# Retention front end: decay tables of head 0 between the modulation dots, scale weights in four transfers, first two blocks tile by tile

### What does this kernel compute?

```python
m_lat = jnp.split(cond_lat @ ada_w[i] + ada_b[i], 6, axis=-1)      # shift, scale, gates
m_ctx = jnp.split(cond_ctx @ ada_w[i] + ada_b[i], 6, axis=-1)
a_lat = h_lat * (1 + m_lat[1]) + m_lat[0]
a_ctx = h_ctx * (1 + m_ctx[1]) + m_ctx[0]
q, k, v, g = split(a @ w_in)        # for the latent and for the context tokens
# two scans with decay exp(log_gamma) per head and direction, 4 heads;
# the kernel writes them as scores times tables exp(log_gamma * distance)
h_lat = layer_norm(DEEPNORM_ALPHA * h_lat + m_lat[2] * y_lat, ...)
```

### Which lines change?

The distances of both halves of head 0's tables are loaded once at the start, into places of their own in `scores`, which is not yet in use. VectorE interleaves the steps of these tables with the eight dot pairs, and computes the decays after the first pair instead of before it. `scale_w` comes in four transfers of 1 MB instead of two of 2 MB. TensorE takes the first two blocks' latent products together, tile by tile, once `w_lo` of the second block is there, and then both context products. GpSimd multiplies `h` by alpha only after head 0's rotations. `small` moves to the top of the memory, so that tables and scratch don't overlap.

```diff
+SCALE_PARTS = 4
...
+    top = nc.sbuf_usable_end // 32 * 32 - 4 * 96
+    small = Map(nc, top, nc.sbuf_usable_end).sb("small", [P, 96])
+    keep = Map(nc, (nc.sbuf_base + 31) // 32 * 32, top)
...
+    def decay_places(h, x):
+
+        half = WIDE // 2
+        return [t[:, 0:half] for t in ((scores[:, 2 * x, :], scores[:, 2 * x + 1, :]) if h == 0 else (tmp[:, 0, :], tmp[:, 1, :]))]
...
+        def first_blocks(keys, ready):
+
+            numbers = [sched.number[(*key, LAT)] for key in keys]
+            places = [(banks[n % NLIN][:, :], sched.products[n][1] % NSPLIT) for n in numbers]
+            T.wait_ge(s["w_used"], sched.item_of(sched.products[numbers[-1]][1]) + 1)
+            for k in range(KD):
+                T.wait_ge(*ready(LAT)(k))
+                for o, slot in places:
+                    hi, lo = (t[:, slot, k * P:(k + 1) * P] for t in (w_hi, w_lo))
+                    matmul(o, hi, X[LAT][0][:, k, :], start=k == 0, stop=False)
+                    matmul(o, hi, X[LAT][1][:, k, :], start=False, stop=False)
+                    mm = matmul(o, lo, X[LAT][0][:, k, :], start=False, stop=k == KD - 1)
+                    if k == KD - 1:
+                        mm.then_inc(s["product"], 1)
+            bg.drain()
+            for key in keys:
+                product((*key, CTX), X[CTX], ready(CTX))
...
-                T.wait_ge(s[f"loaded_scale_w{b * 2 // KD}"], 16)
+                T.wait_ge(s[f"loaded_scale_w{b * SCALE_PARTS // KD}"], 16)
...
-                        linear_late([(name, h, 0), (name, h, 1)], X, x_ready("mod"))
+                        first_blocks([(name, h, 0), (name, h, 1)], x_ready("mod"))
...
-        for i in range(2):
-            blocks = slice(i * KD // 2, (i + 1) * KD // 2)
+        for i in range(SCALE_PARTS):
+            blocks = slice(i * KD // SCALE_PARTS, (i + 1) * KD // SCALE_PARTS)
             nc.scalar.dma_start(scale_w[:, blocks, :], w["ada_scale_0"][blocks].rearrange("b p k -> p b k")).then_inc(s[f"loaded_scale_w{i}"], 16)
...
                 V.wait_ge(s["roped"], 4 * h)
-                V.wait_ge(s["near_made"], t)
-                V.wait_ge(s["loaded_dist"], 16 * (t + 1))
+                if h:
+                    V.wait_ge(s["near_made"], t)
+                V.wait_ge(s["loaded_dist"], 16 * (t + 1) if h else 32)
...
-            decays()
-            for _ in range(KD):
+            tables = decay_tables(0)
+            for b in range(KD):
                 use_item()
-            at_once(decay_tables(0))
+                if b == 0:
+                    decays()
+                next(tables, None)
+            at_once(tables)
             finish_chunk(0, 1, banks[4][:, 0:2 * KD].rearrange("p (k g) -> p k g", g=2), s["scales"], 1)
             use_item()
-            at_once(modulate(LAT, (s["near_made"], 2)))
+            at_once(modulate(LAT))
...
         def modulate(g):
-            def begin(k):
+            for k in range(KD):
                 h = H[g][:, k, :]
                 G.wait_ge(s["modulated"], X_BASE["mod", g] + k + 1)
                 tensor_scalar(h, h, ALPHA, 1.0, ALU.mult, ALU.mult).then_inc(s["h_scaled"], 1)
-
-            return one_apart(KD, begin, lambda k: None)
...
             at_once(decay_tables(0))
-            at_once(modulate(LAT))
-            bg.append(modulate(CTX))
             for h in range(RET_HEADS):
...
                     rotate(name, h, 2 * h + i)
+                if h == 0:
+                    for g in BOTH:
+                        modulate(g)
...
+        for x in range(2):
+            dma(decay_places(0, x)[0], w["dist"][:, x * (WIDE // 2):(x + 1) * (WIDE // 2)]).then_inc(s["loaded_dist"], 16)
         for dst, src in zip(rope, (a["cos"], a["sin"])):
             dma(dst[:, :], src).then_inc(s["loaded_rope"], 16)
         retention()
```

More of the change, by code:

```diff
@@ L292, in ev @@
         return s[f"{by}_evicted"], n
-    keep = Map(nc, (nc.sbuf_base + 31) // 32 * 32, nc.sbuf_usable_end)
+    top = nc.sbuf_usable_end // 32 * 32 - 4 * 96
+    small = Map(nc, top, nc.sbuf_usable_end).sb("small", [P, 96])
+    keep = Map(nc, (nc.sbuf_base + 31) // 32 * 32, top)
     h_lat = keep.sb("h_lat", [P, KD, NLAT])
@@ L318, in program @@
     log_gamma = keep.sb("log_gamma", [P, 8])
-    small = keep.sb("small", [P, 96])
     PHASE, END = keep.at, keep.end // 32 * 32
@@ L1075, in decay_tables @@
                 n = min(half, NLAT + P - c0)
-                d, e1, e2, fo = tmp[:, 0, 0:half], tmp[:, 1, 0:half], near[:, c0:c0 + half], far[:, c0:c0 + n]
+                (d, e1), e2, fo = decay_places(h, x), near[:, c0:c0 + half], far[:, c0:c0 + n]
                 yield
@@ L1082, in decay_tables @@
                 activation(e2, e2, ACT.Exp, scale=neg_lg[:, 4 + h:5 + h]).then_inc(s["decayed"], 1)
-                A.wait_ge(s["loaded_dist"], 16 * (t + 1))
+                A.wait_ge(s["loaded_dist"], 16 * (t + 1) if h else 32)
                 A.wait_ge(s["ret_scored"], 8 * h)
@@ L2085, in decay_tables @@
                 t = 2 * h + x
[L2086 to L2089, removed]
+                (d, e1), e2 = decay_places(h, x), near[:, c0:c0 + half]
+                if h:
+                    G.wait_ge(s["roped"], 4 * h)
+                    G.wait_ge(s["near_made"], t)
+                    dma(d, w["dist"][:, c0:c0 + half]).then_inc(s["loaded_dist"], 16)
                 yield
```

### What did one profiled run look like?

How to read it: one execution, slowest core, us unless ns; L and a number is a source line. 1 busy time by engine, 2 the same in 40 slices (tenths; PEclk the granted TensorE clock), 3 DMA queues, 4 the chain that set the end, 5 groups by cost and what they waited for, 6 DMA issues and landing times.

```text
span 3167.1 us, 36992 instructions
## 1 busy us (share of the span) xinstructions
PE 3004.4 (95%) x15120; PEld 2402.9 (76%) x15120; DVE 1458.0 (46%) x2164; ACT 1013.2 (32%) x1653; POOL 307.7 (10%) x395
## 2 busy tenths in 40 slices
PE   6999999998899999979999899998988999999998
PEld 5878788785688888868877578885766678778886
DVE  6547242324655554245555433335554544343333
ACT  2232222222521221245554422223463432232222
POOL 2011010102400000042330200002000000000000
PEclk9999999999899999999999999999998999999999
DMA  6324121111243432111111234322221123323331
GB/s 227 110 75 147 61 63 50 40 50 51 86 123 129 131 122 87 58 54 56 52 56 44 75 126 126 99 87 69 75 67 55 61 85 96 100 84 94 100 94 67
DMA packets 82233, 271.98 MB, mean 86 GB/s; under 512 B 11407, under 2 KB 14777, under 8 KB 81408
## 3 DMA queue, kind: packets, MB, share of 16 engines
q1 hardware_dynamic: 73296, 248.55, 25.3%
q0 software_dynamic: 7280, 16.68, 1.7%
q10 hardware_dynamic: 1488, 4.38, 0.3%
HBM read 267.36 MB, written 8.95 MB: 87 GB/s over the span
## 4 chain that ended last, share of the span: by engine, by line
PE 84%; DVE 7%; ACT 6%; DMA 1%; issue 1%; POOL 1%; ACTq 0%; DVEq 0%
PE bank L575 25%; PE bank L576 24%; PE bank L578 21%; PE bank L580 3%; PE bank L688 3%; PE bank L766 2%; PE bank L621 2%; PE bank L756 1%; PE bank L662 1%; PE bank L663 1%; DVE x_lat_lo L1483 1%; DVE small L1750 1%; ACT w_hi L958 1%; PE bank L784 1%; DVE dot_out L1438 1%
## 5 line engine op out<-in xcount | busy, mean ns | idle before, releaser
L575 PE MATMUL bank<-x_lat_hi,w_hi 128*128 128x512 f32 x2128 | 872.2, 410 | 49.8 <-DVE x_lat_lo L1483 38.2
L576 PE MATMUL bank<-x_lat_lo,w_hi 128*128 128x512 f32 x2128 | 838.4, 394 | 0.0
L1427 DVE TENSOR_TENSOR w_lo<-w_raw,w_hi 128x1024 fp32r<-128x1024 f32 (+3 forms) x410 | 479.9, 1171 | 633.6 <-ACT w_hi L958 632.4
L578 PE MATMUL bank<-x_lat_hi,w_lo 128*128 128x512 f32 x1862 | 734.0, 394 | 0.0
L958 ACT ACTIVATE w_hi<-w_raw 128x1024 fp32r<-128x1024 f32 (+3 forms) x410 | 400.9, 979 | 517.7 <-PE bank L580 454.4
L575 PEld LDWEIGHTS bank<-x_lat_hi,w_hi 128*128 128x128 f32 x2128 | 404.4, 190 | 180.4 <-issue 68.5
L576 PEld LDWEIGHTS bank<-x_lat_lo,w_hi 128*128 128x128 f32 x2128 | 405.8, 191 | 77.8 <-issue 4.3
L578 PEld LDWEIGHTS bank<-x_lat_hi,w_lo 128*128 128x128 f32 x1862 | 354.2, 190 | 77.6
L575 PE MATMUL bank<-x_ctx_hi,w_hi 128*128 128x256 f32 x864 | 255.4, 296 | 4.4 <-DVE x_ctx_lo L1483 2.0
L576 PE MATMUL bank<-x_ctx_lo,w_hi 128*128 128x256 f32 x864 | 245.2, 284 | 0.0
L1438 DVE CUSTOM_DVE_ANT_0 dot_out<-w_raw,cond 128x1024 bf16<-128x1024 f32 x176 | 221.2, 1257 | 10.1 <-DMA w_raw<-in_ada 6.4
(11 more groups left out here) (330 smaller groups left out, 3967.7 us busy)
## 6 DMA issues: line engine op xcount, KB each, us to landing
w_raw<-in_w SPq DMA_DIRECT2D x180, 512.0 KB, 3.5
w_raw<-in_ada SPq DMA_DIRECT2D x88, 512.0 KB, 4.4
w_raw<-in_in SPq DMA_DIRECT2D x62, 512.0 KB, 3.5
w_raw<-in_ret_in SPq DMA_DIRECT2D x48, 512.0 KB, 3.5
w_raw<-in_na_qkv SPq DMA_DIRECT2D x24, 512.0 KB, 3.6
w_raw<-in_w SPq DMA_DIRECT2D x24, 384.0 KB, 2.9
w_raw<-in_ret_out SPq DMA_DIRECT2D x32, 256.0 KB, 2.5
scale_w<-in_ada_scale ACTq DMA_DIRECT2D x2, 2048.0 KB, 20.2
```

Source lines behind the costliest of these rows:

```text
L575: matmul(o, hi, x[0][:, k, :], start=k == 0, stop=False)
L576: matmul(o, hi, x[1][:, k, :], start=False, stop=False)
L578: matmul(o, lo, x[0][:, k, :], start=False, stop=False)
L1427: tensor_tensor(w_lo[:, slot, 0:n], w_raw[:, i % NRAW, 0:n], w_hi[:, slot, 0:n].bitcast(F32), ALU.subtract).then_inc(s["w_used"], 1)
```

### How fast was the old version?

| | |
|---|---|
| median of 3 runs | 3167.96 us (3167.64 to 3169.79) |
| the profiled execution's own time | 3168.34 us |
| its span in the profile | 3167.1 us |
| mean granted TensorE clock | 0.982 of full speed |
| TensorE matmul busy | 3004.4 us (95%) |
| VectorE busy | 1458.0 us (46%) |
| ScalarE busy | 1013.2 us (32%) |
| GpSimd busy | 307.7 us (10%) |
| chain that ended last | PE 84%, DVE 7%, ACT 6%, DMA 1% |

### What happened to the run time?

The kernel needs nearly the same time, 0.41% less.

The changed kernel takes 3155.32 us (median of 5 runs, 3154.55 to 3155.95) against 3167.96 us before: a ratio of 0.9959 with a 95% interval of 0.9944 to 0.9974, so 12.6 us faster.

The account below looks back on a forecast made before the run. The third block's start on TensorE was taken as the bound: modulation near 41.6 us, plus 13.4 us, plus 18.6 us of products, gives 73.6 against 81.16 us, 7.5 us less: 3160.4 us, range 3157.0 to 3164.6 us.

Parts of the forecast that it names:

- the third block of weights on TensorE would start 7.5 us sooner: Start of the third block's latent product on TensorE: near 73.6 us instead of 81.16 us, the whole predicted gain.
- that nothing changes after the third block: From about 81 us on TensorE runs nearly without a gap, so only the third block's start counts; no gain taken behind it.
- the front end: The work ahead of the third block's start; predicted to end near 73.6 us instead of 81.16 us.
- The scales: TensorE's scale matmuls, 27.47 us: a half-size first transfer lets them start about 5 us sooner and end near 40 us.
- The dots and tables: VectorE before the modulation: table steps fill gaps of the dots, some 1.4 us remain, done at about 40.0 us.
- TensorE's slow start: The first two latent products take about 1.9 us beyond 5.47 us each, as TensorE starts slowly after idling.
- From modulation to the end of the second `w_lo`: Stretch from modulation's start near 41.6 us to 55.0 us: 13.4 us instead of 14.68 us, without GpSimd scaling h beside it.
- The two context products: TensorE's last work before the third block: two products at 2.87 us each, 5.74 us together.
- The later scaling of `h`: About 12 us of GpSimd beside VectorE's head 0 work, falling into slack; slower only if it stalls TensorE, near 3175 us.
- both blocks wait for the second `w_lo`: Given back: the first block no longer runs during the modulation; both latent products start only at 55.0 us.

### Why was the prediction wrong?

The prediction said 3160.4 us, as sum of one place: the third block of weights on TensorE would start 7.5 us sooner, and everything after it would be as before. The direction was right; both parts of that sum were not, and three quarters of the gain came from a part of the change that the sum had no term for.

**The step that failed most: that nothing changes after the third block.** The move of the scratch columns (`small`) to the top of the memory got no price. It is the main cause of the measured gain. It puts the tiles behind them (hidden tiles of the feed-forwards, attention outputs) 384 bytes lower, so that they lie a multiple of 512 bytes from the weights. Matmuls of 512 columns that stream these tiles then follow each other after 226.7 instead of 233.3 ns. With that move alone the kernel took 3160.8 us beside 3169.8 us for the kernel before, with the start of the work unchanged. With the rest of the change and without the move it took 3163.9 us. With the tiles 128 bytes higher and nothing else moved, which makes the distance a multiple of 512 as well, it took 3160.5 us. With those tiles at their old addresses and all tiles ahead of them 384 bytes higher, it took 3158.1 us. From the third block to the end, the kernels in which the distance between streamed tile and weights is a multiple of 512 took 3075.6 to 3077.7 us, and the two with the old distance 3085.6 and 3085.9 us. Of the 12.4 us between the spans, 9.3 us arise behind the third block and go back to this move, and 3.05 us are the front end.

**The scales: start about 5 us sooner, said the prediction; it was 0.76 us.** The first quarter of `scale_w` landed at 16.22 us, where a half had landed at 16.98 us. The small transfers ahead of it in its queue end late in both kernels; the last of them is `ident` (size, us from issue to landing; changed kernel):

```profile
ident<-in_ident ACTq DMA_DIRECT2D x1, 64.0 KB, 9.6
```

It was issued at 1.72 us and landed at 11.3 us (11.1 us before). From about then on, the share of the bandwidth counts. These are the queues' packets and MB, first of the kernel before from 10 to 17 us, then of the changed kernel from 10 to 16.2 us; q10 carries `scale_w`, q1 the weight blocks, q0 the loads that GpSimd issues.

```profile
q10 hardware_dynamic: 637, 2.41, 83.9%
q1 hardware_dynamic: 154, 0.52, 18.3%
```

```profile
q10 hardware_dynamic: 390, 1.45, 58.9%
q1 hardware_dynamic: 220, 0.82, 33.2%
q0 software_dynamic: 89, 0.25, 10.7%
```

Before, the queue of `scale_w` moved 2.41 MB in 7.0 us, or 344 GB/s; in the changed kernel it moved 1.45 MB in 6.2 us, or 234 GB/s. The rest went to the weight loads, which the changed kernel asks for sooner because its dots start at 8.43 us instead of 11.79 us, and to q0, which now has the distances of both halves to bring. But 5 us was too much to hope for even without that. Before, the queue had moved 0.68 MB by 12.5 us, 0.18 MB of it small transfers, and moved 2.04 MB from 12 to 17 us; at that pace the first MB of `scale_w` would have been through at about 13.9 us, some 2 to 3 us ahead of the half, an estimate. With two transfers of 2 MB in the changed kernel, the scales started at 20.03 us. From 15 to 17 us both queues of the changed kernel were at work:

```profile
q10 hardware_dynamic: 103, 0.41, 51.9%
q1 hardware_dynamic: 101, 0.41, 51.1%
```

The Trainium skill, page "DMA: Bandwidth & Descriptors", section "Queues, rings and completion order", says that each DMA engine takes turns between the queues that have work for it; the 0.41 MB of either queue here agree.

The dots and tables were done at 38.30 us (1.7 us sooner than predicted), but waited 5.25 us for the scales, so the modulation began at 45.15 us and not at 41.6 us. This step alone cost 3.55 us.

**TensorE's slow start: 1.9 us said the prediction; it was 2.9 us.** The two latent products took from 58.57 to 72.36 us, 13.8 us, against two times 5.47 us at full pace. Matmuls of the changed kernel in that stretch:

```profile
59.59 0.63 PE L611 MATMUL bank<-x_lat_hi,w_lo 128*128 128x512 f32 x1
...
60.01 0.63 PE L609 MATMUL bank<-x_lat_hi,w_hi 128*128 128x512 f32 x1
...
64.87 0.40 PE L609 MATMUL bank<-x_lat_hi,w_hi 128*128 128x512 f32 x1
...
65.10 0.39 PE L610 MATMUL bank<-x_lat_lo,w_hi 128*128 128x512 f32 x1
```

At 59.59 us one follows the other after 0.42 us, at 64.87 us after 0.23 us. The engine had sat idle for 14.9 us, and stayed at the slow pace for some 5.7 us. The windows view of the middle of this stretch (TensorE's granted clock is the third column from the end) seems to say otherwise:

```profile
59.00:64.00 5.00, 5.00 (x13) 3.84 (x13) 3.61 (x7) 1.19 (x2) 0.00 (x0) 1.00 0.78 275
```

But this 1.00 is no reading. The records of the granted clock in this trace begin at 64.5 us, just as the spacing falls, and the view counts the time ahead of them as full clock. Where the kernel before has records, from 67.7 to 71.1 us, a spacing of 0.43 us goes with a granted clock of 0.50:

```profile
67.70:71.10 3.40, 3.40 (x9) 2.65 (x8) 2.19 (x3) 1.06 (x1) 0.00 (x0) 0.50 0.86 260
```

So at the start of a trace the spacing of matmuls is to be read. The Trainium skill, page "TensorE: Matmul & The Clock Gate", section "What's actually happening", puts the engine at 1.2 GHz after idling and at 2.4 GHz once it is busy; the spacings of 0.42 and 0.23 us, nearly two to one, agree.

**What held.** From modulation to the end of the second `w_lo` the prediction had 13.4 us, and 13.37 us were measured. The modulation was slower with GpSimd beside it: one step of it on VectorE, before and then after, from the two timelines.

```profile
53.78 0.72 DVE L1495 TENSOR_SCALAR tmp<-h_lat,mod 128x512 f32<-128x512 f32 x1
```

```profile
47.12 0.55 DVE L1521 TENSOR_SCALAR tmp<-h_lat,mod 128x512 f32<-128x512 f32 x1
```

It took 0.72 us with GpSimd scaling `h` beside it, and 0.55 us without. The two context products took 5.75 us (5.74 predicted). The later scaling of `h` costs TensorE nothing that shows: without the move of the scratch columns, the changed kernel took 3085.6 us from the third block on, and the kernel before 3085.9 us. The prediction also saw that both blocks wait for the second `w_lo`. With the first block alone during the modulation again, the third block started at 73.40 us instead of 78.11 us and the kernel took 3150.9 us, so tile by tile gives back 4.7 us.

In all the front end came out 4.5 us short of the forecast (3.55 us scales, 0.95 us slow start), and the part without a price brought 9.3 us.

### What carries over to other kernels?

An allocation that moves is a change of its own: list which tiles shift, and compare the pace of matmuls on them before looking for a cause in waits. If TensorE's busy time falls while the count of matmuls stays, look at the mean by tile and form first. Splitting a transfer helps its first part only as far as the queue ahead of it and the other queues leave it bandwidth, and joining two products so that both wait for the later operand gives up work that had filled a wait.

### What did the runs show of the hardware?

In this kernel, matmuls of 128x128 weights and 512 columns, both fp32r (the type of the split parts), follow each other after 226.7 or 233.3 ns at full pace, and which of the two goes by the addresses of the tiles. With the streamed tile 384 bytes beyond a multiple of 512 from the weights they were slow, with a multiple of 512 they were fast. They became fast when the streamed tile moved by -384 or by +128 bytes, and also when the weights and all other tiles ahead moved by +384 bytes and the streamed tile stayed. Other distances were not tried, and the weights were not moved alone. For 256 columns no such gain shows: the context's hidden tiles took 281 to 282 ns before and 282 to 283 ns after. Why the distance counts was not shown.
